# Last four experts as a group of their own, and the first expert's inputs gathered in two parts

**Trace summary.** The page is one execution under the profiler, slowest core; times in us unless marked ns, Lnnn a source line. Parts: engine busy times, 40 slices in busy tenths (PEclk is TensorE's granted clock), DMA queues, the critical chain, the costliest instruction groups (busy, mean ns, idle before and its releaser), DMA issues.

```text
span 1244.4 us, 14380 instructions
## 1 busy us (share of the span) xinstructions
PE 1197.8 (96%) x5711; PEld 578.2 (46%) x5711; DVE 336.2 (27%) x806; ACT 216.0 (17%) x421; POOL 28.2 (2%) x63
## 2 busy tenths in 40 slices
PE   7999999999999999999999996999999999999987
PEld 5777777453443434344343432434434343433432
DVE  3444114142312222222312121132221322232223
ACT  2555402120100100010100111300100100000024
POOL 1000100000000000000000022000000000000000
PEclk9999999999999999999999999899999999999999
DMA  9834673359999999999999999999999999999921
GB/s 301 287 135 148 194 287 135 135 220 429 423 427 429 427 427 428 430 427 429 428 428 429 429 428 426 397 429 427 428 427 428 429 428 428 428 428 429 424 114 38
DMA packets 51212, 447.04 MB, mean 359 GB/s; under 512 B 8102, under 2 KB 9222, under 8 KB 26360
## 3 DMA queue, kind: packets, MB, share of 16 engines
q1 hardware_dynamic: 48464, 440.30, 85.5%
q0 software_dynamic: 2592, 6.10, 1.6%
q10 hardware_dynamic: 112, 0.03, 0.0%
HBM read 444.90 MB, written 1.88 MB: 359 GB/s over the span
## 4 chain that ended last, share of the span: by engine, by line
PE 83%; DMA 13%; ACT 1%; DVE 1%; POOL 1%; issue 0%; SPq 0%; ACTq 0%; DVEq 0%
PE ps L1010 29%; PE ps L718 16%; PE ps L1028 15%; DMA ring<-in_w_gate_up 11%; PE ps L909 7%; PE ps L1042 5%; PE ps L866 2%; PE ps L1118 2%; DMA out<-work 2%; PE ps L989 1%; PE ps L979 1%; POOL out L687 1%; PE ps L754 1%; PE ps L712 1%; ACT work L1321 1%; PE ps L1125 1%
## 5 line engine op out<-in xcount | busy, mean ns | idle before, releaser
L1010 PE MATMUL ps<-ring,work 128*64 128x512 f32 x2032 | 443.6, 593 | 7.0 <-DMA ring<-in_w_gate_up 6.9
L1010 PEld LDWEIGHTS ps<-ring,work 128*64 128x64 f32 x2032 | 144.9, 137 | 287.4 <-issue 266.5
L1028 PE MATMUL ps<-ring,work 128*64 128x512 f32 x1024 | 226.8, 596 | 5.6 <-ACT work L1321 5.4
L718 PE MATMUL ps<-work,ring 128*128 128x288 f32 x752 | 184.5, 407 | 0.0
L718 PEld LDWEIGHTS ps<-work,ring 128*128 128x128 f32 x752 | 142.6, 190 | 40.5 <-issue 1.7
L1028 PEld LDWEIGHTS ps<-ring,work 128*64 128x64 f32 x1024 | 70.8, 137 | 143.0 <-issue 127.8
L1804 DVE TENSOR_SCALAR work<-ps 128x512 f32<-128x512 f32 x32 | 22.1, 691 | 372.4 <-PE ps L1010 372.4
L909 PEld LDWEIGHTS ps<-work,x_tok 128*128 128x128 f32 x816 | 98.9, 199 | 16.6 <-issue 15.2
L909 PE MATMUL ps<-work,x_tok 128*128 128x128 f32 x816 | 102.3, 286 | 2.5 <-ACT work L1315 1.3
L1371 ACT ACTIVATE work<-work 128x512 f32<-128x512 f32 x32 | 20.1, 630 | 415.9 <-DVE work L1804 415.9
L1669 DVE TENSOR_SCALAR work<-iota_slot,slot,stat 128x64 f32<-128x64 f32 x102 | 25.8, 310 | 229.6 <-PE ps L1028 229.5
(11 more groups left out here) (223 smaller groups left out, 592.8 us busy)
## 6 DMA issues: line engine op xcount, KB each, us to landing
ring<-in_w_gate_up SPq DMA_DIRECT2D x127, 2048.0 KB, 22.9
ring<-in_w_down SPq DMA_DIRECT2D x64, 2048.0 KB, 26.7
ring<-in_w_in SPq DMA_DIRECT2D x7, 2048.0 KB, 14.4
ring<-in_w_proj_b SPq DMA_DIRECT2D x2, 2048.0 KB, 7.8
ring<-in_w_proj_a SPq DMA_DIRECT2D x2, 2048.0 KB, 8.9
ring<-in_w_out SPq DMA_DIRECT2D x2, 2048.0 KB, 12.3
ring<-in_w_ple_gate SPq DMA_DIRECT2D x4, 1024.0 KB, 30.3
ring<-in_w_in SPq DMA_DIRECT2D x2, 1024.0 KB, 8.6
```

The costliest lines, as they stand in the source:

```text
L718: mm = pe.matmul(out(b), lhs, rhs, start=(k == 0), stop=(k == len(pairs) - 1))
L1010: mm = pe.matmul(ps[half(g), b, :], xg[:, k, i % 2, :], rows[k % 2][:, at + 512 * g:at + 512 * g + 512], start=False, stop=(k == KC - 1))
L1028: mm = pe.matmul(ps[half(g), b, :], hT[:, 4 * j + k, :], whole_piece(s)[:, at + 512 * g:at + 512 * g + 512], start=False, stop=(4 * j + k ...
```

**Old kernel.**

- median of 3 runs: 1248.51 us (1246.95 to 1248.77)
- profiled execution: 1246.14 us, span 1244.4 us
- PE busy: 1197.8 us (96%)
- DVE, ACT busy: 336.2 us, 216.0 us
- DMA: 447.04 MB, mean 359 GB/s
- PE idle ahead of the gate-up product (L1010): 7.0 us, 6.9 of it released by the weights' DMA
- hidden block of one expert: transposes (L979), copy (L1321): 22.2 / 32 = 0.69 us, 0.585 us
- SyncE's queue waiting for PE to free a place (L575, on L1028 and L1010): 399.4 and 395.4 us

**Reference program.**

```python
def moe(u, w_router, b_router, w_gate_up, b_gate_up, w_down, b_down):
    ...
    logits = (t @ w_router + b_router).astype(jnp.float32)
    vals, idx = lax.top_k(logits, TOP_K)          # 4 of 32
    wts = jax.nn.softmax(vals, axis=-1)
    comb = ...                                    # token x expert weights
    for e in range(N_EXPERTS):
        gu = t @ w_gate_up[e] + b_gate_up[e]      # 1024 x 2048
        gate = jnp.minimum(gu[:, :D_EXPERT], SWIGLU_LIMIT)
        up = jnp.clip(gu[:, D_EXPERT:], -SWIGLU_LIMIT, SWIGLU_LIMIT)
        h = (up + 1.0) * (gate * jax.nn.sigmoid(SWIGLU_ALPHA * gate))
        out = out + comb[:, e:e + 1] * (h @ w_down[e] + b_down[e])   # 1024 x 1024
```

**Modification.** The last quad is taken out of the loop and written behind the passes that are run only if needed. In it the gather of a next pair, the selection matrices for it and the scaling of the result are left out. The column offsets of `slot` and the counts in the semaphore waits are moved to suit.

For the first pair, only channel blocks 0 to 3 of tiles 2 and 0 (8 blocks, one of the four channels ahead of the last transposes and logits) are gathered ahead. The bias sums of the first expert are started before the wait for tile 1's selection. Then come tile 1's blocks for channels 0 to 3, the products of channels 0 and 1, and all three tiles of channels 4 to 7 (12 blocks) between the products of channels 1 and 2. The ranks of tiles 2 and 0 are counted within the last output projection, and VectorE writes their selection before it adds that projection's result.

```diff
+FIRST_INPUTS = [(("xg", "ahead"), B_X[0]), (("xg", 0), B_X[1]), (("xg", 2), B_X[0]), (("xg", 4), B_X[1])]
...
+LAST = NE - 4
...
-            with sp.Fori(0, QUADS - 1) as quads:
+            with sp.Fori(0, QUADS - 2) as quads:
                 quad_pieces(quads, quads * 4 + 4)
             sp.wait_ge(passes_ready, 1)
             more = sp.value_load(passes_i[0:1, 1:2], min_val=0, max_val=PASSES - 1)
             with sp.If(more > 0):
                 with sp.Fori(0, more) as c:
                     with sp.Fori(0, QUADS) as q4:
-                        quad_pieces(c * QUADS + q4 + (QUADS - 1), q4 * 4)
+                        quad_pieces(c * QUADS + q4 + (QUADS - 2), q4 * 4)
+            quad_pieces(more * QUADS + (QUADS - 2), LAST)
...
-            out_block(1, 1, range(4), b)
+            out_block(1, 1, range(2), b)
             router_logits(0)
-            out_block(1, 1, range(4, KC), b)
+            out_block(1, 1, range(2, 5), b)
...
-            b = begin("rank_ahead")
-            tile_ranks(b, 2, [])
-            tile_ranks(b, 0, [2]).then_inc(filled[b], 1)
+            ranks = begin("rank_ahead")
+            tile_ranks(ranks, 2, [])
+            tile_ranks(ranks, 0, [2]).then_inc(filled[ranks], 1)
+            out_block(1, 1, range(5, KC), b)
             turn_residual(1, 0)
+
+            x_blocks = [x_tok[:, t, :].rearrange("p (j c k) -> p j k c", c=P, k=2) for t in range(TT)]
+
+            def gather_block(b, c, t, start, stop):
+
+                return pe.matmul(ps[:, b, (c % 4) * P:(c % 4) * P + P], x_blocks[t][:, c // 2, c % 2, :], sel[t],
+                                 start=start, stop=stop)
+
+            def gather_ahead(channels):
+
+                for c in channels:
+                    for t in TILES[:2]:
+                        mm = gather_block(inputs_ahead, c, t, t == TILES[0], t == TILES[1])
+                return mm
+
+            pe.wait_ge(sel_ahead, 1)
+            inputs_ahead = begin(("xg", "ahead"))
+            gather_ahead(range(1))
             turn_residual(1, 1)
             router_logits(1)
-
-            x_blocks = [x_tok[:, t, :].rearrange("p (j c k) -> p j k c", c=P, k=2) for t in range(TT)]
-
-            def gather_block(b, c, t, start, stop):
-
-                return pe.matmul(ps[:, b, (c % 4) * P:(c % 4) * P + P], x_blocks[t][:, c // 2, c % 2, :], sel[t],
-                                 start=start, stop=stop)
-
-            pe.wait_ge(sel_ahead, 1)
-            for h in range(2):
-                b = begin(("xg", 0, h))
-                for c in range(4 * h, 4 * h + 4):
-                    for t in TILES[:2]:
-                        mm = gather_block(b, c, t, t == TILES[0], t == TILES[1])
-                mm.then_inc(filled[b], 1)
+            gather_ahead(range(1, 4)).then_inc(filled[inputs_ahead], 1)
...
-            pe.wait_ge(sel_ready, 1)
-            for h in range(2):
-                b = begin(("xg", 1, h))
-                for c in range(4 * h, 4 * h + 4):
-                    mm = gather_block(b, c, TILES[-1], True, True)
-                mm.then_inc(filled[b], 1)
...
+            def gather_last_tile(c0):
+
+                b = begin(("xg", c0))
+                for c in range(c0, c0 + 2):
+                    mm = gather_block(b, c, TILES[-1], True, True)
+                mm.then_inc(filled[b], 1)
+
+            def gather_rest():
+
+                b = begin(("xg", 4))
+                for c in range(4, KC):
+                    for t in TILES:
+                        mm = gather_block(b, c, t, t == TILES[0], t == TILES[-1])
+                mm.then_inc(filled[b], 1)
+
             def weigh_gate_up(Q, i, m, late):
 
+                first = isinstance(m, int) and m == 0
                 for k in range(KC):
-                    if i % 2 == 0 and k % 4 == 0:
+                    if first and i == 0 and k == 2:
+                        gather_rest()
+                    if first and i == 0 and k in (0, 2, 4):
+                        wait_read(pe, ("xg", k))
+                    elif i % 2 == 0 and k % 4 == 0 and not first:
...
+            def quad(Q, late, embeds=False, last=False):
 
                 for i in range(4):
                     n, m = Q * 4 + i, Q * 2 + i // 2
                     pe.wait_ge(pick_gu_ready, n + 1)
                     begin_sums("gate", n, pick_gu, 0)
                     begin_sums("up", n, pick_gu, D)
+                    if isinstance(n, int) and n == 0:
+                        pe.wait_ge(sel_ready, 1)
+                        gather_last_tile(0)
+                        gather_last_tile(2)
                     weigh_gate_up(Q, i, m, late or (embeds and i == 2))
...
-                    if i % 2 == 1:
+                    if i % 2 == 1 and not (last and i == 3):
                         gather(m + 1, late or embeds)
...
-            passes = pe.value_load(passes_i[0:1, 0:1], min_val=1, max_val=PASSES)
+            more = pe.value_load(passes_i[0:1, 1:2], min_val=0, max_val=PASSES - 1)
             with pe.Fori(1, LATE_QUAD) as Q:
                 quad(Q, False)
             quad(LATE_QUAD, False, embeds=True)
-            with pe.Fori(LATE_QUAD + 1, QUADS) as Q:
+            with pe.Fori(LATE_QUAD + 1, QUADS - 1) as Q:
                 quad(Q, True)
-            with pe.If(passes > 1):
-                with pe.Fori(1, passes) as c:
+            with pe.If(more > 0):
+                with pe.Fori(0, more) as c:
                     with pe.Fori(0, QUADS) as q4:
-                        quad(c * QUADS + q4, True)
-            add_pair(passes * PAIRS, True)
+                        quad(c * QUADS + q4 + (QUADS - 1), True)
+            quad(more * QUADS + (QUADS - 1), True, last=True)
+            add_pair(more * PAIRS + PAIRS, True, final=True)
...
-            add_out(1, 1)
             slots_of("rank_ahead", slice(0, TT, 2)).then_inc(emptied[turns["rank_ahead"][0]], 1)
-            b = wait_filled(dve, ("xT", 1, 1))
-            V.tensor_copy(xT_last[:, 4:8, :], ps[:, b, :].rearrange("p (c t) -> p c t", c=4)).then_inc(emptied[b], 1)
             wait_read(dve, "rank_ahead")
             select_tile(2, 0)
             select_tile(0, 0).then_inc(sel_ahead, 1)
+            add_out(1, 1)
+            b = wait_filled(dve, ("xT", 1, 1))
+            V.tensor_copy(xT_last[:, 4:8, :], ps[:, b, :].rearrange("p (c t) -> p c t", c=4)).then_inc(emptied[b], 1)
...
+            dve.wait_ge(gain_landed, 16)
+            wait_read(dve, ("xg", "ahead"))
+            for c0 in (0, 2):
+                inputs = wait_filled(dve, ("xg", c0))
+                for c in (c0, c0 + 1):
+                    ins = V.scalar_tensor_tensor(out=xg[:, c, :, :], in0=gathered_block(inputs, c),
+                                                 scalar=gain_pairs[:, c:c + 1], in1=xg[:, c, :, :],
+                                                 op0=ALU.mult, op1=ALU.add)
+                ins.then_inc(emptied[inputs], 1)
+            step(V.tensor_copy(slot[:, :, NCH:NCH + 4], slot[:, :, LAST:NE]))
...
+            inputs = wait_filled(dve, ("xg", 4))
+            V.tensor_tensor(xg[:, 4:8, :, :], ps[:, inputs, :].rearrange("p (c i s) -> p c i s", c=4, i=2),
+                            gain_pairs[:, 4:8].unsqueeze(2).unsqueeze(3).to_broadcast([P, 4, 2, CAP]), ALU.mult) \
+                .then_inc(emptied[inputs], 1)
...
+                    if ends and i >= 2:
+                        pass
...
+                    if not (ends and i == 3):
+                        pick_expert(pick_gu, e + 1).then_inc(pick_gu_ready, 1)
...
+                    if i % 2 == 1 and not (ends and i == 3):
                         gathered(m + 1, late or embeds)
...
```

More of the change, by code:

```diff
@@ L163, in plan_psum @@
     take("rank", 5)
-    for part in range(2):
-        for h in range(2):
-            take(("xg", part, h), B_X[h])
+    for name, b in FIRST_INPUTS:
+        take(name, b)
     late = [("state", i, h) for i in (2, 0, 1) for h in range(2)] + [("pT", t) for t in range(TT)] \
@@ L261, in hybrid_layer @@
         pick_gu = sb("pick_gu", [P, CAP], BF16)
-        slot = sb("slot", [P, TT, NCH + 2])
+        slot = sb("slot", [P, TT, NCH + 4])
         passes_f = sb("passes_f", [P, 4])
@@ L457, in pair_bank, with sums_before @@
             return B_Y[2 * t + h] if t < TT - 1 else B_Y[-1]
-        def sums_before(bank, m, late):
-            return (m * 2 if bank == B_S or bank in B_X else m) + (bank_uses[bank] - 1 + (late_uses[bank] if late else 0))
+        def sums_before(bank, m, late, final=False):
+            return (m * 2 if bank == B_S or bank in B_X else m) + \
+                (bank_uses[bank] - 1 + (late_uses[bank] if late else 0) - (1 if final and bank in B_X else 0))
         def inputs_gathered(bank, m, late):
@@ L1033, in weigh_down, with add_pair @@
                 mm.then_inc(filled[b], 1)
-            def add_pair(m, late):
+            def add_pair(m, late, final=False):
                 chunk_read(pe, "out", m * 2 - 1)
@@ L1040, in add_pair @@
```

(65 more changed lines are left out.)

10 lines of the change are left out of this document (2 added, 8 removed).

**Forecast.** TensorE's first use of weights was taken to gate the weight stream, and TensorE to bound the last expert. Front 2.1 us plus end 2.9 us made 5.0, perhaps 0.5 more from the loop's exit: 1243.2 us, range 1240.6 to 1246.0.

**After the run.** Run time stayed within half a per cent, down by 0.17%.

The kernel takes 1245.56 us (median of 15 runs, 1243.04 to 1248.76); the kernel before, run beside it, 1248.32 us (15 runs, 1246.95 to 1249.64). The ratio is 0.9983 with a 95% interval of 0.9975 to 0.9991, that is 2.1 us faster (1.1 to 3.1); the two medians alone lie 2.8 us apart. The forecast of 1243.2 us lay 5.1 us under the kernel before. Executions of one kernel scatter by 3 to 6 us, so that one profile can't show a difference of 2 us in the total: the profiled execution took 1246.56 us, beside 1246.14 us before. What it shows are the stretches.

A forecast was written before the change was run, and what follows sets the result against it.

The forecast's parts named there:

- The front: Start of the experts: an earlier first use of weights moves the whole stream and the end; 2.1 us estimated to stay.
- What bounds the end: Last expert: TensorE itself is the path, its gather running 5.92 us from 1175.84 while the hidden block is ready at 1178.57.
- The last gather at 2.9 us: Last expert: without the gather, transposes and copy follow the hidden block at once; down product at 1180.0 instead of 1182.90.
- perhaps 0.5 us: End of the kernel: a possible extra gain because the loop's exit no longer stands before the final sums.
- The written-out quad as free: Last four experts: the gain sum charged nothing for fetching the written-out code's instructions, named only as a risk.
- the way to the other side: Down weights bound the last product and instruction fetches stall engines, eating both gains, leaving 1250 us; slower by over 0.2%: 0.03.
- The front's first step: First expert: first product at 265.4 instead of 268.49, and the first piece's place free 3.1 us sooner.
- The front's last step: Weight stream after the first piece: queue runs dry again for about 1 us, yet 2.1 us stays in the stream.

The follow-up runs named there:

- The front alone: The changed kernel with the last quad back in its loop and the last gather back; 0.9991 of the kernel before (0.9981 to 1.0001), 1.1 us faster.
- the end alone: The kernel before with the last quad written out and its gather left out, front as before; 0.9996 (0.9987 to 1.0004), 0.5 us faster.

**Why the prediction missed: half of the mechanism held, and two costs were not in the sum.**

**Main cause.** The time came out within the predicted range of 1240.6 to 1246.0 us, at its upper end, but the change was to bring 5.1 us and brought 2.1 (1.1 to 3.1), and "faster by over 0.2%", given 0.86, did not come: 0.17% is in the class that was given 0.11. Most of the shortfall lies at the end. The last gather was worth its price. Skipped by a branch in the loop, with a little filler so that TensorE didn't rest, it made the kernel 3.0 us faster (1.7 to 4.2). In the form that the change gave it, the last four experts as code of their own and nothing in the gather's place, the same removal made the kernel only 0.5 us faster (1.6 faster to 0.5 slower). Two costs of the form ate most of it, one in the weights' stream (landings 1.6 us late by the end, 0.2 before) and one in TensorE's clock (0.4 to 1.7 us in the down product). The front, which was to bring 2.1 us, measured 1.1 us alone (2.4 faster to 0.1 slower), and by the eighth pair of experts the traces show no gain common to them.

**What bounds the end: right.** The prediction had the weights' stream set the time up to the last expert and TensorE behind it. In the profile of the change TensorE still waits for the last gate-up piece (1.23 us), and for no transfer from there to the final sums.

**The last gather at 2.9 us: right as a price, wrong as a gain.** From the landing of the last gate-up piece to the final sums it took 19.87 us before, and 17.15 us with the gather gone and TensorE kept at work: 2.7 us. In the change it took 17.65 us, and 0.7 us of these 2.2 came from the sums standing no longer behind the loop's exit and the skipped passes (19.13 us with all work kept and the quad written out); the prediction had "perhaps 0.5 us" for that. The failed step is the price of what follows the hidden block, the sum of transposes (0.69 us) and copy (0.59 us) with hand-overs as they ran at the full clock, with the down product left at its length. The down product was to start 2.9 us sooner; counted from the last gate-up landing it started 2.1 us sooner in the change (8.6 us instead of 10.7), and 2.8 us sooner where TensorE was kept at work (7.9 us). Without the gather TensorE is idle for 2.80 us while the hidden block is made, and in the traces of all three kernels that left it idle the granted clock then fell (0.66 to 0.69 between 1180 and 1185 us; 1.00 in all five that had work there). The transposes took up to 1.12 us instead of 0.64, and the down product 7.53, 7.69 and 8.78 us instead of 7.09. The Trainium skill, "TensorE: Matmul & The Clock Gate", Part 1, says that a gate on how busy the array is sets the clock at one of two levels; the traces agree, with 1.00 where TensorE had work and the lower values behind the wait.

**The written-out quad as free: wrong.** The sum had nothing for the fetching of its instructions; the prediction named it only as the way to the other side, with the engines standing still. It happened in all four traces of such kernels, and what it costs is in the weights' stream. With one quad written out, 6 instruction packets of 16 KB instead of 1 go over the DMA engines between 950 and 1180 us, and the weights land 1.6 to 1.9 us late by the end (0.1 to 0.4 us where the quads stay in their loops). With all the work kept and one quad written out the kernel took 0.5 us longer (0.6 faster to 1.6 slower, so undecided), with two on TensorE 2.0 us longer (0.9 to 3.1), with 11 packets and 2.6 us late. How a packet delays a piece isn't shown. TensorE also stands 1.9 to 2.5 us at the start of the last quad, behind the skipped further passes; at the start of a written-out quad that follows the loop directly it doesn't. In the change's profile the last gate-up piece landed 2.3 us later than before: 1.5 us of it came from the stages ahead of the experts, and 1.9 us were lost at the last quad, less 1.1 us by which the stream was early there. Those 1.1 us had come where TensorE got its clock back sooner behind 9.40 us of idle time at the embedding (granted clock 0.89 instead of 0.77 between 770 and 800 us), which nothing in the change touches. The end gave 2.2 us back. The Trainium skill, "Runtime: NRT & Kernel Launch", section "Instruction fetch mechanics", says that instructions come in 16 KiB blocks by DMA, that crossing into a new block is mostly hidden, that a taken branch outside the current pages stalls for a fetch, and that this is one reason why kernels prefer to unroll. The block size agrees, and the jump over the further passes with its 1.9 to 2.5 us fits the stall. The preference for unrolling does not hold here: the loops ran with a single packet in 230 us, and two quads written out cost 2.0 us.

**The front's first step: right.** The first product was to start 3.1 us sooner and did so by 3.0, as did the release of the first piece (11.5 us behind the last output projection instead of 14.5). The second piece's place came free no sooner, as forecast (18.1 us instead of 17.9), and the queue all but ran out in between: from 277 to 278 us, where the second was issued (277.22), the DMA engines were busy for 0.30 of the time.

**The front's last step: not borne out by the traces.** The estimate that 2.1 us of the 3.1 stay in the weights' stream took the stream as bound by DMA from the first piece on, because the rate on the profile's page was 429 GB/s from 280 us on. But TensorE's own progress still sets the issues of the first dozen pieces. The second piece, issued to a queue all but run out, needed 7.6 us to land, where it had needed 9.4 behind the first; a later piece, issued at 321.28 us, again found it nearly empty (8.3 us). Such a piece lands by its issue, and the issue is set by TensorE, which lost nothing of its work: 12 blocks, 3.1 us, moved from before the first product to behind its first quarter. The lead in the landings shrank from 3.3 us at the third piece to nothing at the 17th. Traces have to be compared at the same granted clock behind the first expert. At 0.91 the 17th piece was issued 79.7 us behind the last output projection with the new front, and 79.9 and 80.1 with the old one; at 0.83 after 81.3 us with the new front alone, and 81.2 and 81.3 with the old one. By the eighth pair of experts the new front was 0.4 to 0.6 us sooner at the first clock and 0.4 to 0.5 us later at the second.

**What stays open.** The halves give 1.1 and 0.5 us, the whole 2.1; the intervals hold this, but don't say which half has the rest. The front alone (1.1 us) and the whole less the end alone (1.6 us) both speak for some gain of the front, which the two traces that have it don't show; whether the new front changes how often TensorE keeps its clock behind the first expert can't be told from so few traces. The new front together with the branch and the filler wasn't measured. And 8 of the 15 runs of the change lie between 1243.0 and 1245.6 us, 7 between 1246.6 and 1248.8, while the one profile is from the upper group. Whether in the lower group the fetches delayed fewer pieces, or TensorE had its clock back sooner behind its waits at 286 and 777 us, wasn't seen.

**What to carry to other kernels.**

Taking work out of a loop's last turn by writing the turn out costs the fetch of that code: where the weights' stream has no spare time, leave the turn in the loop and skip the work by a branch (1.2 us gained instead of 0.5, and 3.0 with the filler). Before work is removed from an idle-prone spot, look at what TensorE does in its place: a wait of 2.8 us there cost 0.4 to 1.7 us in the next product, and a bit of filler was worth more than nothing at all. An earlier first transfer need not move the end if the queue runs empty again behind it; look at the time from issue to landing of the next dozen pieces, not at the rate in a slice of 31 us.

**What was not expected of the hardware.**

- Loops replayed almost without fetching: with the last quads in their loop 1 instruction packet in 230 us, with one quad written out 6, with two on TensorE 11. TensorE had no gap where it went from the loop into written-out code (965.13 us), and 1.9 to 2.5 us where it jumped over the further passes first.
- Adding 9 useless blocks (2.39 us of TensorE) to a kernel took 1.1 us off its last stretch (18.28 to 17.15 us), by the clock alone.
- The clock behind one and the same wait differs from run to run. After the first expert TensorE is idle for about 2.7 us in all kernels, and the granted clock between 280 and 300 us was 1.00 in two of the eight traces, 0.91 in three and 0.83 in three; by it the 17th piece was issued up to 2.9 us later (78.4 to 81.3). Behind the 9.40 us of idle time at the embedding it differed as well (0.77 and 0.89 between 770 and 800 us), and the weights came at 398 and 424 GB/s.
